# Decay masks, Gram products and triangular inverse of a gated DeltaNet in compact 64x64 blocks, with the transposed inverse updated by a product of its own

## The chip, the cores and the metric

The kernel runs on one core of a Trainium2 chip. The metric is the device time of one execution in microseconds (us); the median of three runs is compared.

## The reference, cut to what matters

One encoder layer on 1024 positions of width 1024, all in float32: an input projection; sliding-window attention with sinks (branch A); a gated DeltaNet with four heads of 128 (branch B, the recurrent one); a gated merge, an output projection, a layer norm, and a feed-forward part of 4096 with a second layer norm. The change touches this part of branch B, which works in chunks of 64 positions:

```python
g = cumsum(g)                                          # per chunk
decay = exp(where(tril, g[:, None] - g[None, :], -inf))
m_low = where(strict, (k_beta @ k.T) * decay, 0.0)     # 64x64 per chunk
t_inv = triangular_solve(eye + m_low, eye)             # (I + M)^-1
u, w = t_inv @ v_beta, t_inv @ (k_beta * exp(g))
a_intra = (q @ k.T) * decay
# then a scan over the chunks with u, w, a_intra
```

## The kernel before, in words

Positions lie in eight tiles of 128, each of two chunks of 64, and four heads. `step(t, a, n, p)` is one pass of a software pipeline, written out by hand for every engine: it does the attention and the scan of tile `t` (functions `b_...`), the 64x64 algebra of the next tile `a` (`a_trn` to `a_u`), and the first half of the tile after it, `n` (`a_grow`, `a_trq`, `a_trk`, `a_trv`). There are nine passes: the first has no `t`, the eighth no `n`, the ninth neither `a` nor `n`. Each engine executes its instructions in the order written; semaphores tie the engines together.

Branch B for one tile, before: TensorE spreads the cumulative gates over the rows of a bank (`a_grow`), VectorE subtracts the column's gate (`a_d`), in full 128x128 per head, although only the two diagonal 64x64 blocks are used. `a_eargs` adds two masks of 128x128 (0 or a huge number), ScalarE takes the exponentials (`a_exps`). TensorE makes the Gram products of keys with keys (`a_kk`) and with queries (`a_kq`), 128x128 per head; `a_m` multiplies by decay and beta.

The inverse of the unit lower triangular matrix is built in six levels. Level 0 is I minus the masked subdiagonal, transposed by `a_t1`. Level l (1 to 5): VectorE masks M to the blocks of this level (`ml`, in `a_ml`), TensorE multiplies it with the inverse so far (`a_y`), VectorE copies the result (`ys`, in `a_ys`), TensorE multiplies with the inverse `tb` (`a_u`), VectorE subtracts (`a_r`). To have the inverse in the other orientation for the next level, ScalarE copies `rinv` into a block-diagonal 128x128 tile `rb`, TensorE transposes it (`a_tr`), ScalarE copies the result to `tb`. `rinv` holds 64 columns per head, the two chunks stacked on the partitions; `ml`, `rb` and `tb` are 128x128 per head.

Between these groups TensorE works on the gate projections: `fill(n)` issues the next n matmuls (L1610, 512 columns) of two weight blocks, 96 in all per step. The list `full` says how many stand in each gap. GpSimd splits the next weight block into two parts (L654, L657) when a block of 48 is done, and does the rotary embedding of the next tile once the second `b_scores` of the step are out. VectorE's order around the second level is: `a_ys(1)`, `a_r(1)`, `a_d(n)`, `b_prob(t,1)`, `b_on(t)` (the output norm, with an inverse root by Newton steps on tiny tiles), `a_ys(2)`. TensorE's is: `b_scores(t,1)`, fills, `a_y(1)`, fills, `a_u(1)`, `a_grow(n)`, fills, `a_y(2)`, fills, `a_tr(1)`, fills, `a_u(2)`.

Of the kernel before, what the change touches and what calls it, by code (L numbers as in the profile page):

```python
# [29 lines left out]
ALU = mybir.AluOpType  # L30
# [44 lines left out]
C_ID, C_UB, C_MU, C_ML, C_LV, C_ONE = 0, 1, 2, 3, 4, 10  # L75
NC = 11
# [8 lines left out]
def constants():  # L85
# [3 lines left out]
    c = np.zeros((P, NC, P), np.float32)  # L89
    c[:, C_ID] = np.eye(P)  # L90
    c[:, C_UB] = same & (i[:, None] <= i[None, :])
    c[:, C_MU] = np.where(same & (i[:, None] <= i[None, :]), 0.0, -BIG)
    c[:, C_ML] = np.where(same & (i[:, None] > i[None, :]), 0.0, BIG)
    for l in range(6):
        b = 1 << l
        r, q = i[:, None] // b, i[None, :] // b
        c[:, C_LV + l] = same & (r % 2 == 1) & (q == r - 1)
    c[:, C_ONE] = 1.0
# [11 lines left out]
def hybrid_block(nc, A, out):  # L110
    with ExitStack() as ctx:
# [69 lines left out]
        for p in range(2):  # L181
# [3 lines left out]
            att.append(worka(f"att{p}", 512, [P, NH, P]))  # L185
            kdec.append(worka(f"kdec{p}", 512, [P, NH, P]))
        kt = worka("kt", 512, [P, NH, P])
        dnt = worka("dnt", 1536, [P, 3 * NH, P])
        dd = worka("dd", 512, [P, NH, P])
# [4 lines left out]
        mm_ = worka("mm", 512, [P, NH, P])  # L194
        ml = worka("ml", 512, [P, NH, P])
        rb = worka("rb", 512, [P, NH, P])
        tb = worka("tb", 512, [P, NH, P])
# [37 lines left out]
        cst = at("cst", 200, [P, NC, P])  # L235
# [39 lines left out]
        ident = cst[:, C_ID, :]  # L275
# [57 lines left out]
        m_ok = sem("m_ok")  # L333
        at_ok = sem("at_ok")
# [3 lines left out]
        ml_ok = sem("ml_ok")  # L338
        y_mm = sem("y_mm")
        ys_ok = sem("ys_ok")  # L340
        rb_ok = sem("rb_ok")
        u_mm = sem("u_mm")
        rt_mm = sem("rt_mm")
# [93 lines left out]
        def _(sp):  # L437
# [55 lines left out]
            for dst, name in ((cst[:, :, :], "cst"), (G[:, :, G_MASK:NV], "mask"), (convw[:, :, :], "convw"), (sink[:, :], "sink"),  # L493
                              (alog[:, :], "alog"), (dtb[:, :], "dtb"), (dnw[:, :], "dnw")):
                sp.dma_start(dst, A[name]).then_inc(c_in, 16)
# [234 lines left out]
        def _(act):  # L730
# [114 lines left out]
            def a_exps(t):  # L845
                act.wait_ge(earg_ok, t + 1)
                act.activation(qeg[:, :, :], qeg[:, :, :], ACT.Exp)
                act.activation(qn[:, :, :], qn[:, :, :], ACT.Exp, scale=-1.0).then_inc(e_ok, 1)

            def a_t1(t, p):  # L850

                act.wait_ge(t1_mm, t + 1)
                cp(rinv[p][0:CH, :, :], A0h[0:CH, :, 0:CH])
# [1150 lines left out]
```

## Time and profile before

| | before |
|---|---|
| median of 3 runs | 1563.8 us (1559.16 to 1565.53) |
| the profiled execution | 1561.26 us, span 1559.1 us |
| TensorE (PE) busy | 1506.5 us, 97% |
| weight loads (PEld) | 1252.7 us, 80% |
| VectorE (DVE) | 860.0 us, 55% |
| ScalarE (ACT) | 505.1 us, 32% |
| GpSimd (POOL) | 330.5 us, 21% |
| mean granted TensorE clock | 0.989 |

The span runs from the first to the last instruction. Busy times overlap. An fp32 matmul with fp32 operands appears as two records, a fill (operands rounded to fp32r) as one; a matmul's duration contains the pipeline, so the pace is read from one start to the next. The granted clock is 1.00 at the full level and about 0.5 at the lower one.

### The profile page before, as it was taken

To read this page: it belongs to the slowest core of one execution; us is meant where nothing else is said; L and a number is where in the kernel's file an instruction comes from. 1 tells how busy PE (TensorE), PEld (TensorE's weight loads), DVE (VectorE), ACT (ScalarE), POOL (GpSimd) and SP (SyncE) were. 2 spreads that over 40 slices of the span, in tenths; PEclk is the share of its full clock that TensorE was granted. 3 is DMA by queue.
4 is the path that set the end of the run, shared out by engine and by line. 5 is a ranking of instruction groups with operands and counts; after the bars stand their busy time and mean duration, and the time that the engine had idled before them with its cause. 6 is when DMAs were issued, how large, how long until landed. Compare 5 with 4: busy or idle time off the path is not lost.

```text
span 1559.1 us, 20461 instructions
## 1 busy us (share of the span) xinstructions
PE 1506.5 (97%) x7542; PEld 1252.7 (80%) x7542; DVE 860.0 (55%) x1559; ACT 505.1 (32%) x1146; POOL 330.5 (21%) x345
## 2 busy tenths in 40 slices
PE   8999999999999999999999899999999999999996
PEld 7888888788787788777888778888888888888885
DVE  3555325656666665546436843333333467777778
ACT  3221225444444443334311322121221244444540
POOL 3666424303322231324573000000000000000000
PEclk9999999999999999999999999999999999999998
DMA  7232432331232122113461234543344276565422
GB/s 211 70 106 94 145 125 75 99 89 45 84 87 85 54 78 80 46 60 129 172 253 41 81 115 162 176 154 130 149 149 162 85 247 222 155 190 167 136 74 108
DMA packets 103957, 190.58 MB, mean 122 GB/s; under 512 B 10640, under 2 KB 50640, under 8 KB 101584
## 3 DMA queue, kind: packets, MB, share of 16 engines
q1 hardware_dynamic: 94960, 170.24, 33.6%
q10 hardware_dynamic: 8928, 19.40, 3.2%
q8 instruction: 45, 0.74, 0.2%
q14 instruction: 24, 0.20, 0.0%
HBM read 131.87 MB, written 57.74 MB: 122 GB/s over the span
## 4 chain that ended last, share of the span: by engine, by line
PE 85%; DVE 11%; issue 2%; ACT 1%; SPq 1%; DMA 0%; ACTq 0%; DVEq 0%
PE ps L1545 14%; PE ps L1546 14%; PE ps L1547 14%; PE ps L1610 10%; PE ps L1939 6%; PE ps L1938 6%; PE ps L1937 6%; PE ps L1618 3%; PE ps L1687 2%; PE ps L1676 1%; PE ps L1747 1%; PE ps L1750 1%; PE ps L1739 1%; PE ps L1728 1%; PE ps L1701 1%
## 5 line engine op out<-in xcount | busy, mean ns | idle before, releaser
L1545 PE MATMUL ps<-x,slh 128*128 128x512 f32 x512 | 199.4, 390 | 2.3 <-DVE x L1377 1.8
L1547 PE MATMUL ps<-x,sll 128*128 128x512 f32 x512 | 199.2, 389 | 0.0
L1546 PE MATMUL ps<-x,slh 128*128 128x512 f32 x512 | 199.2, 389 | 0.0
L657 POOL TENSOR_TENSOR ring2l<-raw,ring2h 128x256 fp32r<-128x256 f32 x180 | 173.7, 995 | 3.6
L1937 PE MATMUL ps<-thi,shi 128*128 128x512 f32 x416 | 161.8, 389 | 0.0
L1938 PE MATMUL ps<-tlow,shi 128*128 128x512 f32 x416 | 161.8, 389 | 0.0
L1939 PE MATMUL ps<-thi,slow 128*128 128x512 f32 x416 | 161.8, 389 | 0.0
L1416 DVE TENSOR_TENSOR hq<-hq 128x512 f32<-128x512 f32 x64 | 44.3, 692 | 208.2 <-ACT hq L1004 208.2
L1004 ACT ACTIVATE hq<-ps 128x512 f32<-128x512 f32 x64 | 38.3, 598 | 274.8 <-PE ps L1547 274.8
L1610 PE MATMUL ps<-xh,ring2h 128*128 128x512 f32 x304 | 127.2, 418 | 0.0
L1610 PE MATMUL ps<-xh,ring2l 128*128 128x512 f32 x304 | 123.7, 407 | 0.0
L654 POOL CAST ring2h<-raw 128x1024 fp32r<-128x1024 f32 x45 | 47.8, 1062 | 357.5 <-PE ps L1610 213.4
L1610 PE MATMUL ps<-xl,ring2h 128*128 128x512 f32 x304 | 123.4, 406 | 0.0
L1545 PEld LDWEIGHTS ps<-x,slh 128*128 128x128 f32 x512 | 96.1, 188 | 22.5 <-issue 2.0
L1547 PEld LDWEIGHTS ps<-x,sll 128*128 128x128 f32 x512 | 96.1, 188 | 20.1
L1545 PE MATMUL ps<-xh,ring2h 128*128 128x512 f32 x288 | 112.2, 390 | 0.0
L1546 PE MATMUL ps<-xl,ring2h 128*128 128x512 f32 x288 | 112.1, 389 | 0.0
L1547 PE MATMUL ps<-xh,ring2l 128*128 128x512 f32 x288 | 112.0, 389 | 0.0
L1546 PEld LDWEIGHTS ps<-x,slh 128*128 128x128 f32 x512 | 96.1, 188 | 19.8
L1450 DVE TENSOR_TENSOR tlow<-b,thi 128x512 fp32r<-128x512 f32 x104 | 71.9, 692 | 59.0 <-ACT thi L731 58.9
L731 ACT ACTIVATE thi<-b 128x512 fp32r<-128x512 f32 x104 | 65.6, 630 | 111.8 <-PE ps L1939 111.8
L1937 PEld LDWEIGHTS ps<-thi,shi 128*128 128x128 f32 x416 | 78.1, 188 | 16.3
(261 smaller groups left out, 2899.4 us busy)
## 6 DMA issues: line engine op xcount, KB each, us to landing
raw<-in_wblk SPq DMA_DIRECT2D x55, 512.0 KB, 3.5
sraw<-hpark SPq DMA_DIRECT2D x104, 256.0 KB, 2.8
hpark<-hq SPq DMA_DIRECT2D x16, 1024.0 KB, 4.8
b<-in_wblk SPq DMA_DIRECT2D x64, 256.0 KB, 3.5
wraw<-in_wblk SPq DMA_DIRECT2D x30, 512.0 KB, 3.4
park<-ub ACTq DMA_DIRECT2D x50, 256.0 KB, 2.0
hpark<-hq SPq DMA_DIRECT2D x16, 768.0 KB, 4.2
park<-cout ACTq DMA_DIRECT2D x12, 512.0 KB, 2.6
```

What stands on the lines that cost most here:

```text
L654: pool.tensor_copy(hi[:, :, :], src).then_inc(w_hi, 1)
L657: ins = pool.tensor_tensor(lo[:, k:k + 2, :], src[:, k:k + 2, :], hi[:, k:k + 2, :].bitcast(F32), ALU.subtract)
L731: cp = lambda o_, i_: act.activation(o_, i_, ACT.Copy)
L1450: tt(tlow[m][:, :], src[:, :], thi[m][:, :].bitcast(F32), ALU.subtract).then_inc(ltl_ok if last else tl_ok, 1)
L1545: mm(outp, lh, rh, start=start, stop=False)
L1546: mm(outp, lh, rl, start=False, stop=False)
L1547: return mm(outp, ll, rh, start=False, stop=stop)
L1610: ins = mm(ps[h][:, :], w, x_, start=(r == 0), stop=(r == 23))
L1618: last = pe.transpose(bank[:, h, :], src(h), ident)
L1937: mm(outp, shi[s][:, ts], thi[m][:, :], start=first, stop=False, skip_group_check=True)
L1938: mm(outp, shi[s][:, ts], tlow[m][:, :], start=False, stop=False, skip_group_check=True)
L1939: return mm(outp, slow[s][:, ts], thi[m][:, :], start=False, stop=final, skip_group_check=True)
```

## The change

- Masks, decays and M are kept as [128, heads, 64]: the two chunks of a tile stacked on the partitions, 64 columns each. The constants shrink accordingly (`M_MU`, `M_ML`, `M_ID`, `M_L0` to level 5).
- `a_d` makes the difference in two half-partition operations and adds both masks (`eml`, `emu`); these additions move from `a_eargs` to it, the exponentials move behind `a_eg`. A new `a_ee` multiplies the decay by beta, and by the level-0 mask.
- `a_kk` and `a_kq` are 64x64 products per chunk; their keys are read from `kq`, and the tile `kt` is gone.
- The matrix M is used unmasked in `a_y`; the level's mask is applied to the result in `a_ys`.
- `rb`, `a_tr`, `a_rb` and `a_tb` are gone. The transposed inverse is updated by its own product (in `a_u`, to `ut_mm`) and a subtraction on VectorE (in `a_r`), with two buffers `tb`.
- The fill list changes with the gaps; it still sums to 96.

```diff
-C_ID, C_UB, C_MU, C_ML, C_LV, C_ONE = 0, 1, 2, 3, 4, 10
-NC = 11
+M_MU, M_ML, M_ID, M_L0 = 0, 1, 2, 3
+NM = 9
+NCOL = 3 * P + NM * CH
...
+        half = lambda bank, i: bank[:, i * NH * CH:(i + 1) * NH * CH].rearrange("p (h c) -> p h c", h=NH)
+        chunks = (slice(0, CH), slice(CH, P))
...
             def a_kt_qt(t, p):
                 act.wait_ge(tkn_mm, t + 1)
-                cp(kt[:, :, :], A1h)
+                cp(kq[p][:, :, 0:4:3, :], A1[:, :].rearrange("p (h c i) -> p h c i", h=NH, c=2))
                 act.wait_ge(tqn_mm, t + 1)
                 cp(qt[:, :, :], A0h).then_inc(qt_ok, 1)
-                cp(kq[p][:, :, 0, :], A1h[:, :, 0:CH])
-                cp(kq[p][:, :, 3, :], A1h[:, :, CH:P]).then_inc(kt_ok, 1)
...
             def a_exps(t):
                 act.wait_ge(earg_ok, t + 1)
-                act.activation(qeg[:, :, :], qeg[:, :, :], ACT.Exp)
-                act.activation(qn[:, :, :], qn[:, :, :], ACT.Exp, scale=-1.0).then_inc(e_ok, 1)
+                act.activation(eml[:, :, :], eml[:, :, :], ACT.Exp, scale=-1.0)
+                act.activation(emu[:, :, :], emu[:, :, :], ACT.Exp).then_inc(e_ok, 1)
...
-            def a_rb(t, l, p):
-
-                act.wait_ge(r_ok, 4 * t + l)
-                cp(rb[0:CH, :, 0:CH], rinv[p][0:CH, :, :])
-                cp(rb[CH:P, :, CH:P], rinv[p][CH:P, :, :]).then_inc(rb_ok, 1)
-
-            def a_tb(t, l):
-                act.wait_ge(rt_mm, 4 * t + l)
-                cp(tb[:, :, :], A1h).then_inc(tb_ok, 1)
...
             def a_d(t, p):
                 dve.wait_ge(grow_mm, t + 1)
-                tt(dd[:, :, :], C1h, bc(sc(p, G_CUM), P), ALU.subtract).then_inc(d_ok, 1)
+                for r in chunks:
+                    ins = tt(dd[r, :, :], C1h[r, :, r], bc(gs[p][r, G_CUM:G_CUM + NH], CH), ALU.subtract)
+                ins.then_inc(d_ok, 1)
+                dve.wait_ge(d_ok, t + 1)
+                tt(eml[:, :, :], dd[:, :, :], bh(msk(M_ML)), ALU.add)
+                tt(emu[:, :, :], dd[:, :, :], bh(msk(M_MU)), ALU.add).then_inc(earg_ok, 1)
+
+            def a_ee(t, p):
+
+                dve.wait_ge(e_ok, t + 1)
+                tt(eml[:, :, :], eml[:, :, :], bc(sc(p, G_BETA), CH), ALU.mult).then_inc(ee_ok, 1)
+                dve.wait_ge(ee_ok, 2 * t + 1)
+                tt(em0[:, :, :], eml[:, :, :], bh(msk(M_L0)), ALU.mult).then_inc(ee_ok, 1)
...
-                dve.wait_ge(tqn_mm, t + 1)
-                tt(qn[:, :, :], dd[:, :, :], bh(cst[:, C_ML, :]), ALU.add)
-                dve.wait_ge(qegt_ok, t + 1)
-                tt(qeg[:, :, :], dd[:, :, :], bh(cst[:, C_MU, :]), ALU.add).then_inc(earg_ok, 1)
...
+                dve.wait_ge(ee_ok, 2 * t + 2)
+                tt(ml[:, :, :], half(A0, 0), em0[:, :, :], ALU.mult).then_inc(m_ok, 1)
+                tt(mm_[:, :, :], half(A0, 0), eml[:, :, :], ALU.mult).then_inc(m_ok, 1)
+                dve.wait_ge(m_ok, 2 * t + 1)
+                tt(tb[0][:, :, :], bh(msk(M_ID)), ml[:, :, :], ALU.subtract).then_inc(t1_ok, 1)
                 dve.wait_ge(kq_mm, t + 1)
...
             def a_ys(t, l):
                 dve.wait_ge(y_mm, 5 * t + l)
-                dve.tensor_copy(ys[:, :, :], A0[:, 0:NH * CH].rearrange("p (h c) -> p h c", h=NH)).then_inc(ys_ok, 1)
+                tt(ys[:, :, :], half(A0, 0), bh(msk(M_L0 + l)), ALU.mult).then_inc(ys_ok, 1)
+
+            def a_r(t, l, p):
                 if l < 5:
-                    a_ml(t, l + 1)
-
-            def a_r(t, l, p):
+                    dve.wait_ge(ut_mm, 4 * t + l)
+                    dve.wait_ge(t1_ok, t + 1)
+                    tt(tb[l % 2][:, :, :], tb[(l - 1) % 2][:, :, :], half(A0, 0), ALU.subtract).then_inc(tb_ok, 1)
                 dve.wait_ge(u_mm, 5 * t + l)
...
             def a_kk(t, p):
                 pe.wait_ge(qt_ok, t + 1)
                 for h in range(NH):
-                    last = mm(A0h[:, h, :], kt[:, h, :], kt[:, h, :], start=True, stop=True)
+                    for c, r in enumerate(chunks):
+                        last = mm(half(A0, 0)[r, h, :], kq[p][:, h, 3 * c, :], kq[p][:, h, 3 * c, :], start=True, stop=True)
                 last.then_inc(kk_mm, 1)
...
+            def blocks(outp, lhs, rhs):
+
+                for h in range(NH):
+                    for r in chunks:
+                        last = mm(outp[r, h, :], lhs[r, h, :], rhs[r, h, :], start=True, stop=True)
+                return last
...
-                for h in range(NH):
-                    last = mm(A0[:, h * CH:(h + 1) * CH], ml[:, h, :], rinv[p][:, h, :], start=True, stop=True)
-                last.then_inc(y_mm, 1)
+                pe.sem_inc(waited, 1)
+                blocks(half(A0, 0), mm_, rinv[p]).then_inc(y_mm, 1)
...
-                for h in range(NH):
-                    last = mm(A1[:, h * CH:(h + 1) * CH], tb[:, h, :], ys[:, h, :], start=True, stop=True)
-                last.then_inc(u_mm, 1)
-
-            def a_tr(t, l):
-
-                pe.wait_ge(rb_ok, 4 * t + l)
-                trans(A1h, lambda h: rb[:, h, :]).then_inc(rt_mm, 1)
+                pe.sem_inc(waited, 1)
+                if l < 5:
+                    blocks(half(A0, 0), ys, tb[(l - 1) % 2]).then_inc(ut_mm, 1)
+                blocks(half(A1, 0), tb[(l - 1) % 2], ys).then_inc(u_mm, 1)
...
-            full = [6, 4, 8, 6, 4, 6, 5, 6, 6, 8, 4, 3, 4, 4, 4, 5, 5, 4, 4]
+            full = [5, 5, 8, 8, 6, 7, 6, 5, 6, 6, 5, 5, 6, 5, 5, 8]
```

## Rows read from the trace of the kernel before

**Rows 1.** The page, busy us, share of the span, instructions:
```profile
PE 1506.5 (97%) x7542; PEld 1252.7 (80%) x7542; DVE 860.0 (55%) x1559; ACT 505.1 (32%) x1146; POOL 330.5 (21%) x345
```

**Rows 2.** TensorE's timeline, a steady step: start us, us, instruction, [idle before]:
```profile
442.12 1.11 PE L1728 MATMUL ps<-st,kq 128*128 128x128 f32 x8
...
445.99 0.40 PE L1610 MATMUL ps<-xh,ring2l 128*128 128x512 f32 x1
446.32 1.08 PE L1739 MATMUL ps<-xs,rinv 64*64 64x128 f32 x8
447.33 1.16 PE L1655 MATMUL ps<-kt 128*128 128x128 f32 x8
...
458.12 0.65 PE L1713 MATMUL ps<-prt,vch 128*64 128x256 f32 x4
458.70 0.50 PE L1610 MATMUL ps<-xh,ring2h 128*128 128x512 f32 x1
...
463.24 0.47 PE L1610 MATMUL ps<-xl,ring2h 128*128 128x512 f32 x1
...
464.47 0.39 PE L1610 MATMUL ps<-xh,ring2h 128*128 128x512 f32 x1
...
465.51 0.48 PE L1610 MATMUL ps<-xl,ring2h 128*128 128x512 f32 x1
465.83 0.39 PE L1610 MATMUL ps<-xh,ring2l 128*128 128x512 f32 x1
...
468.56 0.65 PE L1618 MATMUL ps<-cst,gs 128*128 128x128 f32 x4 [0.39 <-ACT gs L731]
...
474.77 0.39 PE L1610 MATMUL ps<-xl,ring2h 128*128 128x512 f32 x1
477.50 1.10 PE L1687 MATMUL ps<-ys,tb 128*128 128x64 f32 x8 [2.35 <-DVE ys L1214]
...
496.67 1.13 PE L1728 MATMUL ps<-st,kq 128*128 128x128 f32 x8
```

**Rows 3.** TensorE's waits, whole span: us in total, times, longest us:
```profile
PE ps L1687 <- DVE ys L1214: 17.7, 8, 3.4
...
PE ps L1618 <- DVE tb L1205: 0.9, 1, 0.9
```

**Rows 4.** VectorE's timeline in the same step:
```profile
469.25 0.69 DVE L1163 TENSOR_TENSOR dd<-ps,gs 128x512 f32<-128x512 f32 x1 [0.62 <-PE ps L1618]
...
472.35 0.16 DVE L1080 TENSOR_TENSOR nwv<-nwv,ssb 128x4 f32<-128x4 f32 x1
472.55 0.94 DVE L1081 SCALAR_TENSOR_TENSOR nwv<-nwv 128x4 f32<-128x4 f32 x1
...
477.04 0.41 DVE L1214 COPY ys<-ps 128x256 f32<-128x256 f32 x1
477.38 0.67 DVE L1210 TENSOR_TENSOR ml<-mm,cst 128x512 f32<-128x512 f32 x1
```

**Rows 5.** GpSimd's timeline in the same step:
```profile
473.55 2.80 POOL L657 TENSOR_TENSOR ring2l<-raw,ring2h 128x256 fp32r<-128x256 f32 x4
```

**Rows 6.** Weight loads of two lines: ns min/median/max, first and last start us:
```profile
L1676 PEld LDWEIGHTS ps<-rinv,ml x320: 186/192/333, 246.6 to 658.3; 128*128 128x128 f32 x160
...
L1739 PEld LDWEIGHTS ps<-xs,rinv x128: 129/133/133, 277.9 to 678.0; 64*64 64x64 f32 x128
```

**Rows 7.** Stretches: length, engines' busy us (instructions), granted clock, DMA share, GB/s:
```profile
309.10:316.00 6.90, 6.90 (x30) 6.51 (x30) 0.91 (x2) 3.81 (x19) 0.00 (x0) 0.51 0.25 78
...
367.20:370.60 3.40, 3.40 (x19) 3.40 (x18) 0.57 (x2) 0.96 (x3) 0.00 (x0) 0.51 0.38 137
...
640.20:647.10 6.90, 5.94 (x24) 5.55 (x24) 1.93 (x4) 1.43 (x3) 0.00 (x0) 0.51 0.25 76
```

**Rows 8.** TensorE's timeline, the first matmuls of two earlier steps:
```profile
273.66 1.11 PE L1728 MATMUL ps<-st,kq 128*128 128x128 f32 x8
...
331.42 0.78 PE L1728 MATMUL ps<-st,kq 128*128 128x128 f32 x5
```

More of the change, by code:

```diff
@@ L88, in constants @@
     same = (i[:, None] // CH) == (i[None, :] // CH)
[L89 to L98, printed above, removed]
+    r, q = i[:, None] % CH, np.arange(CH)[None, :]
+    m = np.zeros((P, NM, CH), np.float32)
+    m[:, M_MU] = np.where(r <= q, 0.0, -BIG)
+    m[:, M_ML] = np.where(r > q, 0.0, BIG)
+    m[:, M_ID] = r == q
+    m[:, M_L0] = (r % 2 == 1) & (q == r - 1)
+    for l in range(1, 6):
+        m[:, M_L0 + l] = ((q >> l) % 2 == 1) & ((r >> l) == (q >> l) - 1)
+    c = np.concatenate([np.eye(P), same & (i[:, None] <= i[None, :]), np.ones((P, P)), m.reshape(P, NM * CH)], 1).astype(np.float32)
     inv = (np.float32(10000.0) ** (-np.arange(0, HD, 2, dtype=np.float32) / np.float32(HD))).astype(np.float32)
@@ L897, in step @@
                 if t is not None: b_exps(t, 0)
-                if a is not None: a_exps(a)
                 if t is not None: b_pt(t, 0)
@@ L1301, in step @@
                 if a is not None: a_ys(a, 5)
+                if n is not None: a_ee(n, 1 - p)
                 if n is not None: a_vb(n, 1 - p)
@@ L1309, in _ @@
             a_kn(0, 0)
+            a_ee(0, 0)
             a_vb(0, 0)
@@ L1654, in a_kk @@
                 for h in range(NH):
-                    last = mm(A0h[:, h, :], kt[:, h, :], kt[:, h, :], start=True, stop=True)
+                    for c, r in enumerate(chunks):
+                        last = mm(half(A0, 0)[r, h, :], kq[p][:, h, 3 * c, :], kq[p][:, h, 3 * c, :], start=True, stop=True)
                 last.then_inc(kk_mm, 1)
             def a_kq(t, p):
-                pe.wait_ge(kt_ok, t + 1)
+                pe.wait_ge(qt_ok, t + 1)
                 for h in range(NH):
-                    last = mm(A1h[:, h, :], kt[:, h, :], qt[:, h, :], start=True, stop=True)
+                    for c, r in enumerate(chunks):
+                        last = mm(half(A1, 0)[r, h, :], kq[p][:, h, 3 * c, :], qt[:, h, r], start=True, stop=True)
                 last.then_inc(kq_mm, 1)
@@ L1665, in a_t1 @@
                 pe.wait_ge(t1_ok, t + 1)
-                trans(A0h, lambda h: tb[:, h, :]).then_inc(t1_mm, 1)
+                pe.wait_ge(m_ok, 2 * t + 2)
+                pe.sem_inc(waited, 1)
+                for h in range(NH):
+                    for r in chunks:
+                        last = mm(half(A0, 1)[r, h, :], tb[0][r, h, :], ident[r, r], start=True, stop=True)
+                last.then_inc(t1_mm, 1)
+            def blocks(outp, lhs, rhs):
+                for h in range(NH):
+                    for r in chunks:
+                        last = mm(outp[r, h, :], lhs[r, h, :], rhs[r, h, :], start=True, stop=True)
+                return last
             def a_y(t, l, p):
-                pe.wait_ge(ml_ok, 5 * t + l)
                 if l == 1:
+                    pe.wait_ge(m_ok, 2 * t + 2)
                     pe.wait_ge(r0_ok, t + 1)
                 else:
+                    pe.wait_ge(tb_ok, 4 * t + (l - 1))
                     pe.wait_ge(r_ok, 4 * t + (l - 1))
-                for h in range(NH):
-                    last = mm(A0[:, h * CH:(h + 1) * CH], ml[:, h, :], rinv[p][:, h, :], start=True, stop=True)
-                last.then_inc(y_mm, 1)
+                pe.sem_inc(waited, 1)
+                blocks(half(A0, 0), mm_, rinv[p]).then_inc(y_mm, 1)
             def a_u(t, l, p):
@@ L1749, in b_ds @@
                 for h in range(NH):
-                    last = mm((O0h, C0h)[c][other, h, :], att[p][r, h, r], vn[r, h, :], start=False, stop=(h == NH - 1), skip_group_check=True)
+                    last = mm((O0h, C0h)[c][other, h, :], att[p][r, h, :], vn[r, h, :], start=False, stop=(h == NH - 1), skip_group_check=True)
                 last.then_inc(o_mm, 1)
@@ L1786, in step @@
                 fill(f[8])
-                if a is not None: a_tr(a, 1)
-                fill(f[9])
                 if a is not None: a_u(a, 2, p)
```

84 lines of the change are left out of this document (28 added, 56 removed).

## The prediction

> **What bounds the kernel now.** I read the page first: TensorE is busy 97% of the span [rows 1], VectorE 55%, so only two things can move the end, TensorE's own work and its waits. The change touches 220 to 700 us, where attention, the recurrent branch and the gate projections are interleaved in eight tiles of work (nine passes of `step`). There I read TensorE's timeline of one steady step [rows 2]: it starts at 442.12 and the next at 496.67, so 54.55 us. The fills (L1610 matmuls of 512 columns, 96 a step) follow each other at 0.23 us. TensorE stands idle once in earnest: the fill at 474.77 is done by about 475.0 and the second inverse level's `a_u` starts at 477.50, having waited 2.35 us for VectorE's `ys`. All waits of this kind make 17.7 us, eight of them, the longest 3.4 [rows 3]: one in each of the seven steps that have both branches, and a trifle. A short stop stands in the same stretch: `a_grow` waits 0.39 us for ScalarE's `gs` [rows 2].
>
> The last view is VectorE's timeline between `a_grow` and the second `ys` [rows 4]. VectorE works without a gap from `dd` at 469.25 to `ys` at 477.04: the softmax of the second chunk and the whole output norm (`b_prob`, `b_on`) stand in its order ahead of `a_ys(2)`. Some of these tiny operations take 0.94 us where their neighbour takes 0.16; they fall into GpSimd's split of the weights [rows 5]. So a step is two pieces: from the end of `b_scores(t,1)` (fill at 463.24) to `a_u(2)` at 477.50, 14.26 us, set by VectorE's chain, and the other 40.29 us, set by TensorE's work.
>
> **The prices on TensorE.** An fp32 matmul is two passes. With 128 weight columns a pass costs 0.11 us whether 128 or 64 columns move: between the fills at 464.47 and 465.51 lie one fill and the 8 passes of `a_y` (64 moving), 0.81 us for them [rows 2]; the weight load sets the pace. A load of 64 columns takes 133 ns against 192 [rows 6], 0.06 less, so a load of 64 columns holds the array about 0.055 us, and with 64 moving columns a pass should cost 0.055. The new blocks double the number of passes (two chunks in place of one masked 128x128). The question is whether the two chunks' passes run side by side. The nearest row says yes: `b_pv` (L1713) puts two 64-column halves of the array to work, 4 passes of 256 moving columns; one behind the other they would take 4 x 0.21 = 0.85 us, and the next fill starts 0.58 after the first [rows 2].
>
> Rows also show a toll for changing the array's shape. From a fill to the 64x64 matmuls of `b_vn` it is 0.33 us (445.99 to 446.32) against 0.23. The 8 passes of `b_vn` need 8 x 0.109 = 0.87, but the next group starts after 1.01 (447.33). The fill after L1713 needs 0.34 to its successor. So a paired `a_y` costs 0.09 (in) + 0.44 (8 paired passes, the first one late) + 0.15 (last start to the next group) + 0.09 (next fill late) = 0.77, against 0.90 now (fill 464.47 to fill 465.83, less two fills). Per step:
> - `a_y`: 0.13 less each, five times.
> - `a_u` with the new product for the transposed inverse: 0.77 + 0.44 = 1.21, against `a_u` 0.90 and the transposes of `rb` 0.44 = 1.34: 0.13 less, four times; the fifth, without the product, 0.13 less.
> - `a_kk`, `a_kq`: each follows a 64-row group, so the toll in is paid already: 0.32 less each.
> - `a_t1`: twice 8 half-sized passes for 4 transposes of 0.11, and it stays in the shape of `b_ds`: nothing.
> Together 1.95 us. If tolls vanished it would be near 4; if the pairs did not overlap, each group of 8 paired passes would cost 0.44 more (rival B).
>
> **The moves of the fills.** The fill list keeps 96. From `b_scores(t,1)` to `a_u(2)` it now has 7+6+5+6 = 24 against 6+5+6+6+8 = 31, and one transpose group leaves this stretch. The stretch is set by VectorE, so what leaves it shortens nothing there, but 7 x 0.23 = 1.6 us of fills now lengthen the other piece, where TensorE sets the pace.
>
> **VectorE's chain.** In this chain `a_d` grows from one operation of 0.60 us to four: two half-partition subtractions and the two mask additions that stood in `a_eargs`. An operation of 256 elements takes 0.41 and the next one starts 0.34 after it, at 477.38 [rows 4], so 1.45: 0.85 more. GpSimd is in its rope work there; two all-SBUF operations could be held as the row of 0.94 was, 0 to 0.8 more in all; I take 0.3, as only some of the neighbours are held. `ys` with a mask stays at 0.41. What the change takes from VectorE (the 512-element `ml` masks, `mm`, `att`, `qn`, `qeg`, about 5 us a step) lies ahead of `b_scores(t,1)` or behind `ys`, where VectorE waits for TensorE anyway. `a_ee` stands before `vb`, with 1.8 us of fills after `a_u(5)` as cover. ScalarE loses `rb`, `tb` and half of the exponentials; nobody on the chain waits for them, as `gs` still comes after the exponentials of chunk 1. The additional updates of the transposed inverse (0.4 us) precede `r` and end before `a_grow` has its result, as `a_grow` still waits for `gs`. The exponentials moved behind `a_eg` wait for the additions of `a_d`, and what is behind them on ScalarE (a 512-column eviction, `prt`) is needed only after `a_u(2)`.
>
> So the chain piece is 14.26 + 0.85 + 0.3 = 15.4. The other is 40.29 + 1.6 - 1.56 (the 1.95 less the three 0.13 of `a_y` 1, 2 and `a_u` 1, which lie inside the chain) = 40.3. Step: 55.7, +1.2. TensorE's wait at `a_u(2)`: inside the chain stand 5.5 us of fills, 2.7 of `y`, `u`, `y` and 0.4 of `a_grow`, 8.7 in all, so it idles 6.7 us, of it some 6.3 in one piece before `a_u(2)`, where it was 2.35 to 2.5.
> Six steps at +1.2: +7.2. The step without a next tile has no `a_d`: 1.6 - 1.56, nothing. The first step has no attention and no scan: it has no long wait; it gains 1.3 + 0.1 of work and its stop before `a_t1` (0.9 [rows 3]): -2.3. The last step and the smaller constants' transfer: nothing. Sum +4.9 us.
>
> **The clock.** The granted clock falls to 0.51 (the 1.2 GHz level) for 6.9, 3.4 and 6.9 us in this stage [rows 7], each time right behind or in one of the seven waits at `a_u(2)`, the longest among them; four of these waits passed without a fall. The step with the first fall is 331.42 - 273.66 = 57.76 long against 54.55 [rows 2, 8]: 3.2 us lost for 6.9 us of it, so 1.6 for 3.4, and some 2.8 for the third, which begins inside its wait. Behind a wait of 6 us I expect a fall in each of seven steps; part of it will lie in the idle time, so 2.5 us each, 17.5, less 7.6 that the three cost now: +9.9. Bounds: 0 (as often as now) and 7 x 3.2 - 7.6 = +15.
>
> Sum: +14.8 us on the profiled execution's own 1561.3 (span 1559.1) = 1576.1. That execution lies 2.5 us under the median of 1563.8, so 1578 for a median.
>
> **Rivals.**
> A, the forecast: pairs overlap, the wait grows, the clock falls more often: 1572 to 1588. 45%.
> D, as A, but the clock falls no more often than now: 1563.8 + 4.9 = 1568.7 (1563 to 1571). For it: four of the waits now pass without a fall. Against: the longest did not. 20%.
> B, the pairs do not overlap. For it: no row shows two 64-row tiles writing one PSUM bank together; `b_pv`'s two use the same rows and other columns. Nor does a row show passes issued faster than 0.055 us for long. Outside the chain that costs 0.24 for `kk`, `kq`, 3 x 0.31 for `y`, 3 x 0.76 for `u`, 0.31 for the last `u`, 0.44 for `t1` and the fills' 1.6: +5.8; in the chain +0.5 for a later `a_grow`, +1.15 as before: +7.4 a step, +55 in all with the first and the seventh, and +10 of clock: 1629 (1600 to 1640). 22%. The Trainium skill's page "TensorEngine Tiling (Array Packing)" states in its Restrictions and Gotchas that different row tiles cannot access the same PSUM bank at the same time; by that rule B's time comes out. No row of this profile tests it. The page "TensorE: Matmul & The Clock Gate" (Wait — 56ns, not 53.3ns?) names about 62 ns of sequencer time per matmul with hardware decode off; 16 passes would be 0.99 us, an estimate by that page, near B as well.
> C, faster: the hold-ups by GpSimd leave VectorE's chain. The split starts when 48 fills are done and its 2.8 us cost the norm about 2.2 us in rows such as the 0.94. Were it to run elsewhere, the chain would be 13.2 us, the step -1.0, the waits about 4 us, and the sum -2.3 - 6: 1555.5, or 1550 with fewer falls. It decides from a chain of 13.4 us on. Against it: the 48th fill now comes right behind `a_grow`, the split then waits for the rope work, and still meets the norm. 13%.
>
> Faster by over 0.5% (under 1556; 0.5% is about what a measurement of this kernel can tell from no change): C, 0.13. Within: D, 0.20. Slower: A and B, 0.67. The range 1556 to 1618 takes in D, A, the edge of C and the start of B.
>
> **What would show it.** In the new profile: idle before `a_u` some 6 us in each steady step, released by `ys`; step lengths of 55.7 plus what the clock costs; `a_y` groups of 16 passes taking 0.6 us from first start to the next group (1.0 in B); falls of the clock behind every such wait; `a_d` four operations over 1.4 us. The prediction is wrong if the wait before `a_u(2)` is under 4 us, if the pairs take 1.0 us, or if the time between fills is longer somewhere else, for instance before `a_u(1)`.

## The result and the profile after

The changed kernel takes 1579.9 us (median of 4 runs, 1579.27 to 1581.23), the kernel before 1564.14 us (4 runs, 1559.16 to 1565.53): ratio 1.0116, 95% interval 1.0093 to 1.0139, so it is slower. The medians lie 15.8 us apart; by the ratio and its interval it would be 18 us (14.5 to 22). The forecast was 1578.0. The profiled execution of after took 1581.23 us, with a span of 1579.4 and a mean granted clock of 0.977 (before 0.989); its span is 20.3 us longer than that of before.

The page's busy line and the line of TensorE's instruction queue, after:

```profile
PE 1499.2 (95%) x8790; PEld 1224.8 (78%) x8790; DVE 840.6 (53%) x1550; ACT 446.5 (28%) x1024; POOL 329.1 (21%) x345
...
q8 instruction: 70, 1.15, 0.3%
```

The same queue line of the page before:

```profile
q8 instruction: 45, 0.74, 0.2%
```

Against [rows 1] TensorE does 7 us less, with 1248 more records, and the kernel is longer: TensorE's idle time grew by 28 us, from 52.6 to 80.2. The instruction queue moves 70 pieces of code where it moved 45; this stood in no step of the prediction.

TensorE's waits after, us in total, times, longest:

```profile
PE ps L1661 <- DVE ys L1191: 43.8, 8, 6.3
...
PE ps L1720 <- issue: 4.8, 2, 2.5
```

The wait for `ys` was 17.7 us [rows 3]; it is 43.8 in the same eight places. The second row is new: TensorE sits idle twice before the first matmuls of a step (`b_ks`) and nothing in the profile holds it.

TensorE's timeline after, a step that starts behind such a stop, and the start of the next:

```profile
387.00 0.39 PE L1592 MATMUL ps<-xh,ring2l 128*128 128x512 f32 x1
389.91 1.13 PE L1720 MATMUL ps<-st,kq 128*128 128x128 f32 x8 [2.52 <-issue]
...
409.10 0.76 PE L1742 MATMUL ps<-vn,att 64*64 64x128 f32 x5
409.60 0.27 PE L1654 MATMUL ps<-cst,tb 64*64 64x64 f32 x2
409.70 0.27 PE L1742 MATMUL ps<-vn,att 64*64 64x128 f32 x1
409.70 0.28 PE L1654 MATMUL ps<-cst,tb 64*64 64x64 f32 x4
...
410.21 1.16 PE L1693 MATMUL ps<-kr,qb 128*128 128x128 f32 x8
...
412.60 0.40 PE L1592 MATMUL ps<-xh,ring2l 128*128 128x512 f32 x1
412.92 0.68 PE L1661 MATMUL ps<-rinv,mm 64*64 64x64 f32 x16
413.54 0.50 PE L1592 MATMUL ps<-xh,ring2h 128*128 128x512 f32 x1
413.87 0.39 PE L1592 MATMUL ps<-xl,ring2h 128*128 128x512 f32 x1
...
415.12 0.68 PE L1661 MATMUL ps<-tb,ys 64*64 64x64 f32 x16
415.63 0.63 PE L1661 MATMUL ps<-ys,tb 64*64 64x64 f32 x16
416.44 0.65 PE L1600 MATMUL ps<-cst,gs 128*128 128x128 f32 x4 [0.17 <-ACT gs L729]
...
420.07 0.39 PE L1592 MATMUL ps<-xl,ring2h 128*128 128x512 f32 x1
426.75 1.12 PE L1661 MATMUL ps<-tb,ys 64*64 64x64 f32 x16 [6.30 <-DVE ys L1191]
...
448.19 1.05 PE L1720 MATMUL ps<-st,kq 128*128 128x128 f32 x8
```

This step is 448.19 - 389.91 = 58.28 us long, against 54.55 [rows 2]. The group of 16 passes of `a_y` takes 0.62 us (412.92 to 413.54): the pairs overlap. Before `a_u(2)` TensorE waits 6.30 us. The sixteen passes of `a_t1` (L1654) lie among those of L1742 and take hardly any time of their own.

VectorE's timeline in the same step, from `a_d` to the second `ys` (its counterpart is [rows 4]):

```profile
417.12 0.86 DVE L1141 TENSOR_TENSOR dd<-ps,gs 64x256 f32<-64x256 f32 x2 [0.39 <-PE ps L1600]
418.02 0.90 DVE L1144 TENSOR_TENSOR eml<-dd,cst 128x256 f32<-128x256 f32 x1
418.84 0.41 DVE L1145 TENSOR_TENSOR emu<-dd,cst 128x256 f32<-128x256 f32 x1
419.18 0.99 DVE L1217 TENSOR_TENSOR ses<-ses,ssum 128x4 f32<-128x4 f32 x1
...
420.42 1.09 DVE L1219 TENSOR_TENSOR pr<-pr,srd 128x512 f32<-128x512 f32 x1
421.43 0.68 DVE L1240 TENSOR_SCALAR ssb<-ssb 128x4 f32<-128x4 f32 x1
422.15 0.65 DVE L1055 TENSOR_SCALAR nwv<-ssb 128x4 int32<-128x4 int32 x1
...
423.51 0.16 DVE L1057 TENSOR_TENSOR nwv<-nwu 128x4 f32<-128x4 f32 x1
...
426.20 0.41 DVE L1191 TENSOR_TENSOR ys<-ps,cst 128x256 f32<-128x256 f32 x1
```

GpSimd's timeline in the same stretch:

```profile
415.72 2.91 POOL L684 TENSOR_TENSOR qb<-qraw,qsw 64x256 f32<-64x256 f32 x4
419.05 1.10 POOL L652 CAST ring2h<-raw 128x1024 fp32r<-128x1024 f32 x1 [0.42 <-POOL qb L684]
420.23 3.21 POOL L655 TENSOR_TENSOR ring2l<-raw,ring2h 128x256 fp32r<-128x256 f32 x4
```

VectorE is again without a gap from `dd` to `ys`. An addition of 256 elements takes 0.90 where its neighbour takes 0.41, a tiny operation 0.65 to 0.99 where the later ones take 0.16, and each of the long ones starts while one of GpSimd's operations runs; the neighbour of 0.41 starts at 418.84, between two of them (418.63 to 419.05).

Two stretches behind the wait before `a_u(2)`, laid out as [rows 7]:

```profile
425.60:432.30 6.70, 5.55 (x47) 5.27 (x48) 1.85 (x4) 2.24 (x14) 0.00 (x0) 0.50 0.12 49
541.60:551.70 10.10, 6.09 (x48) 5.71 (x49) 4.38 (x14) 2.77 (x17) 0.71 (x2) 0.50 0.18 52
```

The clock is at its lower level (1.2 GHz, shown as 0.50) for all of both. There are seven such stretches in this part of the program, 6.8 us each but for one of 10.2, and each begins inside the wait before `a_u(2)`, 1.0 to 4.0 us ahead of its end; before there were three, two of them right behind the wait.

The seven steps that have both branches, from one first `b_ks` to the next, us. "Chain" runs from the first fill after `b_scores(t,1)` to `a_u(2)`, "other" is the rest, "low" the time at the lower clock:

| step | before | chain | other | low | after | chain | other | low |
|---|---|---|---|---|---|---|---|---|
| 1 | 57.76 | 14.27 | 43.49 | 6.8 | 57.54 | 15.63 | 41.91 | 6.8 |
| 2 | 56.17 | 14.27 | 41.90 | 3.4 | 60.45 | 15.62 | 44.82 | 6.8 |
| 3 | 54.53 | 14.27 | 40.26 | 0 | 58.28 | 15.63 | 42.65 | 6.8 |
| 4 | 54.54 | 14.27 | 40.27 | 0 | 60.58 | 15.62 | 44.95 | 6.8 |
| 5 | 54.52 | 14.27 | 40.25 | 0 | 58.57 | 15.63 | 42.94 | 10.2 |
| 6 | 54.51 | 14.27 | 40.24 | 0 | 58.25 | 15.62 | 42.63 | 6.8 |
| 7 | 56.09 | 14.36 | 41.73 | 6.8 | 54.62 | 14.40 | 40.22 | 6.8 |

The seven steps are 20.2 us longer in sum; the stage starts 1.7 us earlier (271.93 for 273.66 [rows 8]), and all that follows is 1.8 us longer: 20.3, the difference of the spans. Steps 2 and 4 end with the stops of 2.5 and 2.3 us put down to "issue". TensorE's program holds steps 1 to 6 of the table as a loop of three rounds of two steps, and these are the two places where the loop jumps back. The branch instruction itself lasts 4.3 and 4.1 us in the trace of after and 0.2 in that of before.

### The profile page after: what moved, and what is told of

Read it like the earlier page. It is cut to its first block, busy times and chain, and to the rows that moved or that the text cites. A ratio compares the mean times of both kernels' runs of the same rounds, so it can differ in the third digit from the quotient of the medians.

```text
span 1579.4 us, 22891 instructions
## 1 busy us (share of the span) xinstructions
PE 1499.2 (95%) x8790; PEld 1224.8 (78%) x8790; DVE 840.6 (53%) x1550; ACT 446.5 (28%) x1024; POOL 329.1 (21%) x345
## 4 chain that ended last, share of the span: by engine, by line
PE 85%; DVE 10%; issue 2%; ACT 1%; DMA 0%; ACTq 0%; DVEq 0%; SPq 0%
PE ps L1527 14%; PE ps L1528 14%; PE ps L1529 14%; PE ps L1592 12%; PE ps L1923 6%; PE ps L1922 6%; PE ps L1921 6%; PE ps L1661 3%; PE ps L1600 3%; PE ps L1538 1%; PE ps L1739 1%; PE ps L1731 1%; PE ps L1693 1%; PE ps L1742 1%; PE ps L1720 1%
## 5 line engine op out<-in xcount | busy, mean ns | idle before, releaser
L1592 PE MATMUL ps<-xh,ring2l 128*128 128x512 f32 x304 | 128.0, 421 | 0.0
L1529 PEld LDWEIGHTS ps<-x,sll 128*128 128x128 f32 x512 | 96.4, 188 | 20.3
L1529 PE MATMUL ps<-xh,ring2l 128*128 128x512 f32 x288 | 112.0, 389 | 0.0
L1528 PEld LDWEIGHTS ps<-x,slh 128*128 128x128 f32 x512 | 96.5, 189 | 19.9
L1922 PEld LDWEIGHTS ps<-tlow,shi 128*128 128x128 f32 x416 | 78.1, 188 | 16.3
```

The source lines that it names most:

```text
L1528: mm(outp, lh, rl, start=False, stop=False)
L1529: return mm(outp, ll, rh, start=False, stop=stop)
L1592: ins = mm(ps[h][:, :], w, x_, start=(r == 0), stop=(r == 23))
L1922: mm(outp, shi[s][:, ts], tlow[m][:, :], start=False, stop=False, skip_group_check=True)
```

## The experiments

The theory at this point had three parts: (1) the wait before `a_u(2)`, whose length VectorE sets, now takes in seven fills less of TensorE's work; (2) behind each such wait the clock falls; (3) the loop on TensorE, by the records of one round some 2056 instructions where it was some 1420, is loaded anew at each jump back. Rivals: that TensorE's new groups themselves are dearer (pairs side by side only in part), and that the stop at the jump has another cause than the loop's length. Ratios are to the kernel before, run on the same chip. The runs lie on several chips, so a difference from after is taken between the two ratios, of 1562 us.

**Seven fills back in the wait.** The fill list as the old one had it: 31 fills between `b_scores(t,1)` and `a_u(2)`.

```diff
-            full = [5, 5, 8, 8, 6, 7, 6, 5, 6, 6, 5, 5, 6, 5, 5, 8]
+            full = [5, 5, 7, 7, 5, 7, 6, 5, 13, 5, 5, 4, 5, 4, 5, 8]
```

> The changed kernel with only its fill list altered: 31 fills between the second scores and a_u(2) as before, not 24; seven fewer elsewhere. Theory (a chain of VectorE sets that stretch, TensorE's work sets the rest): the chain stays 15.6 us, the idle time before a_u(2) falls from 6.3 to 4.7 us, each step loses 1.6 us, some 10 us in all over the changed kernel's 1579.9, so about 1570, or a few us less if the clock falls less often. Rival (the wait is only displaced, another engine is as late elsewhere): the time stays within 3 us of 1579.9 and a new wait of 1 us or more shows.

Measured: 1566.89 us (10 runs), ratio 1.0034 (1.0022 to 1.0046), 13 us better than after. The chain is 15.73, and the interval from the last start before the wait to `a_u(2)` 5.23 where it was 6.69: seven fills at 0.23 are 1.6 us, and 1.46 left the wait. The clock still falls at all seven waits, but for 3.4 us only at four of them; it also falls twice for 3.4 us where the loop jumps back. So the fills' place was worth some 13 of the 15.8 to 18 us lost. It is part of the change as it stands, and not of its algebra.

**Twenty-two fills into the wait.**

```diff
+            full = [4, 4, 6, 6, 4, 7, 6, 5, 28, 3, 4, 3, 4, 3, 3, 6]
```

> The changed kernel with 46 fills between the second scores and a_u(2), 22 more than it has, taken from all other gaps. Theory: 22 x 0.23 = 5.0 us less idle per step, chain still 15.6 us, 7 steps: -35 us; no wait long enough for the clock to fall, -10 to -15 us more: 1530 to 1545. Rival (the fills elsewhere were cover that is needed): new waits for VectorE or ScalarE in the other stretch eat half or more of it: 1555 or above.

Measured: 1528.42 us (1526.6 to 1531.84), ratio 0.979 (0.9766 to 0.9813): 51 us under after, by the two ratios. TensorE's timeline of this kernel at the same place:

```profile
408.41 0.39 PE L1592 MATMUL ps<-xh,ring2h 128*128 128x512 f32 x1
410.11 0.68 PE L1661 MATMUL ps<-tb,ys 64*64 64x64 f32 x16 [1.32 <-DVE ys L1191]
```

The chain is still 15.62, so VectorE sets it as before; the undisturbed step is 50.51, 7.7 less than in after: 5.1 for 22 fills that now run inside the wait, the rest for the clock. No fall stands at any of the seven waits (mean 0.995). The group behind the wait ends 0.49 after its start here, 0.88 in after (426.75 to 427.63), where the clock was low. The stops at the two jumps are there still (2.21 and 3.84 us from start to start), and behind the longer one stands the only fall of the clock in the seven steps, 3.4 us from 480.2 on:

```profile
479.84 1.76 PE L1720 MATMUL ps<-st,kq 128*128 128x128 f32 x8 [3.45 <-issue]
```

The step that starts with it is 52.24 long against 50.51.

**The masks off the chain.** The two mask additions go behind the second `ys`, the exponentials later on ScalarE.

```diff
@@ ScalarE's order
                 if n is not None: a_eg(n)
-                if n is not None: a_exps(n)
...
                 if n is not None: a_squares_k(n)
+                if n is not None: a_exps(n)
...
@@ VectorE's order
                 if a is not None: a_r(a, 2, p)
+                if n is not None: a_masks(n)
                 if a is not None: a_ys(a, 3)
```

> The changed kernel with the two mask additions of a_d moved behind a_r(2) on VectorE, and their exponentials behind the squares on ScalarE. Theory: the additions cost the chain 0.85 us and some holding up by GpSimd; the chain falls from 15.6 to 14.4 to 14.8 us, six steps, so -5 to -7 us: about 1574. Rival (the growth of the chain comes from elsewhere, such as GpSimd's split meeting more of the norm's operations): the chain stays above 15.3 and the time within 2 us of 1579.9.

Measured: 1572.93 us (1572.46 to 1574.54), ratio 1.0073 (1.0053 to 1.0092), 6.7 us better. The chain falls by 0.70 to 14.93, the interval at `a_u(2)` by as much to 5.99. The two additions took 1.16 us from start to start (418.02 to 419.18), so 0.46 came back: the operations that moved up into their place were held by GpSimd instead. Not all of the 6.7 is the chain's: six steps at 0.70 are 4.2, and the two stops at the jumps happen to be 1.1 us shorter here, with a loop as long as before:

```profile
PE ps L1725 <- issue: 3.7, 2, 2.2
```

**No loop on TensorE.** The three rounds are written out; nothing else changes.

```diff
-            with pe.Fori(0, NT // 2 - 1) as i:
+            for i in range(NT // 2 - 1):
```

> The changed kernel with the three rounds of the loop over steps written out on TensorE (no branch back). In the changed kernel's trace the branch takes 4.3 us and TensorE idles 2.9 and 2.7 us behind it, with code transfers around it, which the kernel before doesn't have. Theory (the longer loop no longer stays in the instruction memory, the branch target is loaded anew): both idle times vanish, -5.2 us, about 1575. Rival (the idle time at the start of a round is a wait for data, as for a_done or the state): both stay, the time stays within 2 us of 1579.9.

Measured: 1575.21 us (1574.78 to 1575.76), ratio 1.0086 (1.0067 to 1.0105), 4.7 better. Both stops are gone; at the place of the first the timeline reads

```profile
387.55 0.39 PE L1592 MATMUL ps<-xh,ring2l 128*128 128x512 f32 x1
387.78 0.94 PE L1720 MATMUL ps<-st,kq 128*128 128x128 f32 x7
```

0.23 from the fill to `b_ks`, 2.91 in after. The chain stays 15.63. The queue still moves 65 pieces of code, with no stop anywhere in the steps, so it is not the loading as such that costs: the stops belong to the jump. The next two runs ask whether its length is what matters.

**The loop 56 instructions shorter.** This kernel leaves seven of the eight products of `a_kq` out, so that the loop has some 2000 instructions.

```diff
             def a_kq(t, p):
...
-                for h in range(NH):
-                    for c, r in enumerate(chunks):
+                for h in range(1):
+                    for c, r in enumerate(chunks[:1]):
```

> The changed kernel, but a_kq issues one of its eight matmuls (the other seven blocks of a_intra are left out, so the output is not the reference's): 28 instructions less per step, 56 less per round of TensorE's loop, which has about 2056 by the count of its records. Theory (the round is just too long to stay in the instruction memory; the kernel before has 1420 and is not reloaded): with about 2000 the branch back takes 0.2 us, no code transfers between the rounds, both idle times of 2.7 us vanish; -5.4 us, and 6 x 0.35 us less work: about 1572. Rival 1 (it must be well below that, as the memory also holds what follows): the idle times stay, about 1578. Rival 2 (length has nothing to do with it): the same.

Measured: 1573.95 us (1572.99 to 1575.82), ratio 1.0076 (1.0051 to 1.0101). Its row of waits:

```profile
PE ps L1720 <- issue: 3.0, 2, 1.5
```

The stops stay, 1.5 us each, and 67 pieces of code are moved: the expectation that they vanish failed, 2000 is still too long. Whether they shrink with the length is open, as the kernels with the full loop have 3.7 to 5.3 in sum.

**The loop 448 instructions shorter.** Here seven of eight products are left out in `a_y`, `a_u` and the transposed update of levels 3 to 5; some 1608 instructions remain.

```diff
-                for h in range(NH):
-                    for r in chunks:
+                for h in range(1 if few else NH):
+                    for r in chunks[:1] if few else chunks:
                         last = mm(outp[r, h, :], lhs[r, h, :], rhs[r, h, :], start=True, stop=True)
```

> The changed kernel, but each group of blocks at levels 3 to 5 issues one matmul of eight (the other blocks of the inverse are left out, so the output is not the reference's): about 1608 instructions per round of TensorE's loop, against 2056, 2000 with the first cut and 1420 in the kernel before. Theory (the loop must fit into the instruction memory with what is loaded ahead): no code transfers between the rounds, the branch back takes 0.2 us, no idle time at the start of the rounds. Rival (the limit is lower still, or it is not the length): idle times of 1 to 2.5 us remain. The time itself also falls by the work left out, about 8 groups of 0.4 us in each of 8 steps.

Measured: 1551.59 us (one run). No row "issue" is among TensorE's waits, steps 1 to 6 are all 54.6 to 54.8 long, and the queue's line is back where it was:

```profile
q8 instruction: 46, 0.75, 0.2%
```

So length decides, and the limit lies between 1608 and 2000 instructions.

The Trainium skill's page "Runtime: NRT & Kernel Launch" (Instruction fetch mechanics) gives TensorE room for 2048 instructions, loaded in pieces of 256, and warns that a taken branch to a place that isn't held makes the engine wait for a load; 2056 instructions are over that, and the 2000 could be too, as a loop seldom begins on a piece's edge (that last step is argued, not measured). The same section says that only two pieces are held; the loops of 1420 and 1608 instructions, which jump back without a load or a stop, speak against that here.

**The two chunks one behind the other.** The same matmuls, ordered by chunk, then head.

```diff
-                for h in range(NH):
-                    for r in chunks:
+                for r in chunks:
+                    for h in range(NH):
                         last = mm(outp[r, h, :], lhs[r, h, :], rhs[r, h, :], start=True, stop=True)
```

> The changed kernel with the matmuls of each group in another order: all heads of the first chunk, then all heads of the second, where the changed kernel alternates the chunks. Theory (alternating matmuls lie in different quarters of the array and run side by side, with 0.055 us per pass of 64 columns): side by side is lost, each group of 16 passes takes 0.44 us more, 0.44 x 3 in y 3 to 5, 2 x 0.44 x 3 in u 2 to 4, 0.44 in the last u, 0.88 for kk and kq, 0.44 for t1: about 5.7 us a step outside the chain, plus 0.4 in it: +6.1 x 7 and 4 in the first step: about 1627. Rival (the engine reorders the matmuls of a group, so the order in which they are written does not matter): within 10 us of 1579.9.

Measured: 1608.3 us (1606.0 to 1608.66), ratio 1.0289 (1.0264 to 1.0314), 27 us over after. TensorE's timeline:

```profile
441.15 0.36 PE L1661 MATMUL ps<-ys,tb 64*64 64x64 f32 x1
441.25 0.31 PE L1661 MATMUL ps<-tb,ys 64*64 64x64 f32 x1
441.31 0.31 PE L1661 MATMUL ps<-ys,tb 64*64 64x64 f32 x1
...
446.82 0.96 PE L1661 MATMUL ps<-rinv,mm 64*64 64x64 f32 x16
447.71 0.65 PE L1705 MATMUL ps<-prt,vch 128*64 128x256 f32 x4
```

Sixteen passes take 0.89 here (446.82 to 447.71), 0.056 a pass, against 0.62 side by side. So the alternation of the two row halves is what makes them overlap, and rival B's forecast of 1.0 for a group was near what passes cost without it. The expectation put the price at 0.44 a group and the kernel near 1627, which was too much: the group costs 0.28 more. At the seam of two products the passes of one are mixed with those of the other, so that a half already free starts on what comes next.

**The kernel before, with its wait filled.** The old algebra with twelve fills more in the last gap before `a_u(2)`.

```diff
-            full = [6, 4, 8, 6, 4, 6, 5, 6, 6, 8, 4, 3, 4, 4, 4, 5, 5, 4, 4]
+            full = [5, 4, 7, 5, 4, 6, 5, 6, 6, 20, 3, 3, 3, 3, 3, 4, 4, 3, 2]
```

> The kernel before with only its fill list altered: 12 more fills between the second scores and a_u(2) (43 of 96), to see what the same remedy gives without the change. Theory (the same chain of VectorE bounds that stretch, 14.3 us): the wait of 2.35 to 2.5 us vanishes, the step becomes 14.3 + 40.3 - 2.8 = about 51.8, seven steps give -17 to -19 us, the clock's falls (7.6 us) go too: 1536 to 1542. The changed kernel with its wait filled stands at 1528, so the compact blocks would then be worth 8 to 14 us. Rival (the compact blocks are worth nothing once both are filled): 1528 or below.

Measured: 1541.6 us (1541.03 to 1542.84), ratio 0.9866 (0.9843 to 0.9889). No wait before `a_u(2)` over 1 us is left, steps are 52.63, the clock 0.993. The expectation had steps of 51.8: with their fills gone, the gaps before `a_u(3)` and `a_u(5)` are 0.2 and 0.5 us longer than the matmuls in them need, the second for ScalarE's `tb`.

**After, with the wait filled and no loop.** The list of the second experiment and the loop written out together.

> The two remedies together: fills moved into the wait (28 behind a_y(2)) and TensorE's rounds written out. Theory (the two are separate): 1528.4 less the 4.7 to 6.0 us of the idle times behind the branch: 1523. Rival (in the filled kernel the branch's idle time hides another wait, such as for GpSimd's weights): 1526 or above.

Measured: 1521.7 us (1520.29 to 1524.0), ratio 0.9739 (0.9714 to 0.9765); steps 50.45, chain 15.57. It ran on the same chip as the one above and is 19.9 us faster. That is what the change is worth with the wait filled in both: 2.2 us a step, although its VectorE chain is the longer one (15.57; in the old algebra 14.27, the stretch of 14.48 with its wait filled being set by TensorE's own work) and still makes TensorE wait 1.3 us a step. The 20 us is a figure between these two lists, neither of which is the best for its kernel: the old one loses 0.7 us a step before `a_u(3)` and `a_u(5)`, the new one the 1.3. Of the 20.2 us between the two profiled spans 16.2 lie in the seven steps, 2.5 ahead of them, and 1.4 behind them, where the clock was low for 21.0 us in the one and 17.1 in the other.

**The same, with the masks moved.** The third experiment's move and a fill list with 48 fills in the chain.

```diff
+            full = [4, 4, 6, 6, 4, 7, 6, 5, 30, 3, 3, 3, 3, 3, 3, 6]
```

> Fills in the wait (now 30 behind a_y(2)), TensorE's rounds written out, and the mask additions moved off the chain. Theory (all three are separate and the chain still ends last by 1.7 us): the chain falls by the 0.7 us that the move gave alone, two more fills stand in it: 50.45 - 1.15 = 49.3 us a step, six steps and a little in the seventh: 1521.7 - 7 = about 1515. Rival (the fills taken elsewhere open a wait there): 1519 or above.

Measured: 1513.59 us (1512.87 to 1514.15), ratio 0.9683 (0.9666 to 0.9699), the fastest of all: 50 us under before, 68 under after by the ratios. Steps are 49.08, the stretch to `a_u(2)` 14.63 (now set by TensorE's own work), no wait for `ys` is left among TensorE's waits, and the clock doesn't fall in any of the seven steps.

**GpSimd's rope work delayed.** Rival C by itself: GpSimd may start the rotary embedding, and the split that follows, only after the second `ys`.

```diff
                     pool.wait_ge(sc_mm, 2 * t)
+                    pool.wait_ge(ys_ok, 5 * t + 2)
```

> The changed kernel, but GpSimd begins the rotary work of the next tile only when a_ys(2) is out, and with it the split of the weights that follows in its order. Theory (GpSimd's work holds up VectorE's operations on the chain: by the rows 0.5 to 1.0 us at nine of them, some 5 us together): the chain falls from 15.6 to 10.6 to 11.5 us, the wait before a_u(2) from 6.3 to about 2 us, the clock falls less: -4.5 x 7 - 8 = about 1540. Rival 1 (these operations are slow for themselves): chain 15.6, no change. Rival 2 (the rotary work or the weights come too late for the next step): the chain is shorter, but a new wait at the next scores or fills takes it back, above 1560.

Measured: 1569.43 us (7 runs, 1567.0 to 1573.85), ratio 1.0046 (1.0029 to 1.0063), 11 better than after; about 1540 was expected. VectorE's timeline:

```profile
415.64 0.42 DVE L1145 TENSOR_TENSOR eml<-dd,cst 128x256 f32<-128x256 f32 x1
...
416.32 0.15 DVE L1218 TENSOR_TENSOR ses<-ses,ssum 128x4 f32<-128x4 f32 x1
...
417.33 0.16 DVE L1241 TENSOR_SCALAR ssb<-ssb 128x4 f32<-128x4 f32 x1
...
428.84 0.87 DVE L1158 TENSOR_SCALAR ssa<-ssa 128x8 f32<-128x8 f32 x1
...
430.57 0.65 DVE L1058 TENSOR_TENSOR nwt<-nwy 128x8 f32<-128x8 f32 x1
```

and GpSimd's and TensorE's:

```profile
428.65 1.04 POOL L652 CAST ring2h<-raw 128x1024 fp32r<-128x1024 f32 x1 [0.42 <-POOL qb L685]
429.77 2.80 POOL L655 TENSOR_TENSOR ring2l<-raw,ring2h 128x256 fp32r<-128x256 f32 x4
```

```profile
421.19 1.12 PE L1662 MATMUL ps<-tb,ys 64*64 64x64 f32 x16 [3.10 <-DVE ys L1192]
...
434.65 0.68 PE L1662 MATMUL ps<-rinv,mm 64*64 64x64 f32 x16 [1.44 <-DVE rinv L1202]
```

The chain is 12.20 instead of 15.63. From `dd` to the second `ys` every operation runs at its short time, 5.88 us instead of 9.08, so GpSimd holds VectorE for 3.2 us there; the other 0.24 is the stop of `a_grow` for `gs`, which is gone here. The wait at `a_u(2)` halves, to 3.1. But GpSimd's work now meets `a_norm`, whose tiny operations take 0.58 to 0.87 in their turn, and with them `a_r(3)` is late: a new wait before `a_y(4)`, at which TensorE sits idle 1.4 to 2.5 us in each of six steps (11.6 in all). The clock falls in each of these six steps, at the first wait, at the second or at both. The hold-up was moved, not removed, which leaves 11 us of gain.

## Why the prediction came out

The measured 1579.9 lies in the middle of the forecast's own case A (1572 to 1588); its wait, its chain, its step length and its falls of the clock were each found. What it left out is the stop at the loop's jump, below.

**The wait (right).** Forecast 6.3 us in one piece before `a_u(2)`, chain 15.4; measured 6.30 and 15.63. Of the chain's growth of 1.36 us, 0.85 was forecast as work and 0.3 as hold-up by GpSimd. With the short times of the run with delayed rope work as the measure, the work from `dd` to `ys` grew by 0.97 (4.91 to 5.88; two half operations of `dd` 0.89 for 0.60, the additions 0.35 and 0.33) and the hold-up by 0.32 (2.88 to 3.20). The prediction's 2.2 for before counted the split alone; the rotary work held `ses` and `pr` for another 0.7.

**TensorE's work (right, with one term off).** The other piece was forecast at 40.3 without falls of the clock. With 22 fills moved into the wait it is 34.89 in a step at full clock, and 22 x 0.23 = 5.06 back makes 39.95. The missing 0.35 is in the main `a_t1`: forecast at no gain, its sixteen passes now slip between those of L1742. From the start of that group to `b_scores(t,1)` it takes 1.11 us (409.10 to 410.21); before, the group and the four transposes took 1.01 and 0.50, one behind the other. A paired `a_y` costs 0.32 + 0.62 + 0.33 from fill to second fill, less two fills 0.81; 0.77 was forecast.

**The clock (right).** Forecast a fall in each of seven steps at 2.5 us. It fell in seven. Against 39.95 at full clock the other piece lost 2.0, 2.2, 2.7, 2.5, 3.0 and 2.7 us in steps 1 to 6 (the stops at the jumps taken out). They differ because only the part of a fall that lies outside the wait costs: in step 1 that is 4.2 us, in step 3 it is 5.6, and in step 1 of the kernel before, whose fall lay wholly behind the wait, it was 6.8 and cost 3.2. That is 0.46 to 0.48 us for each us. The forecast step of 55.7 + 2.5 = 58.2 measured 58.25 and 58.28 in steps 6 and 3. Rival D, that the clock would fall no more often, is out. With waits of 1.3 us and less none of the seven had a fall (the one fall there stands behind the stop of 3.45 us at the jump); with a wait of 4.8 us it fell seven times; the waits of 2.35 us before had a fall at two of six.

**Rival B** is out for this kernel: 0.62 a group, not 1.0. The run with the chunks one by one shows the price had they overlapped at the seams alone, 27 us, where B's working came to some 51 with 0.44 a group. By the rule of the page "TensorEngine Tiling (Array Packing)" of the Trainium skill (Restrictions and Gotchas), no two row tiles access one PSUM bank at the same time. In this trace two 64-row tiles write disjoint partitions of one bank by turns, in 0.039 us a pass where the ordered ones take 0.056, so sharing the bank did not keep them from overlapping; whether both write in the same instant no trace shows. The Trainium skill's page "TensorE: Matmul & The Clock Gate" (Wait — 56ns, not 53.3ns?) gives 62 ns per matmul for the case that hardware decode is off, which would make sixteen 0.99 us; the group's 0.62 does not agree with it, and which case this chip was in no run shows.

**Rival C** had the mechanism right and no lasting place for it: taken out of the chain, the hold-ups came back 12 us later, on `a_norm`, and the time was 1569, not its 1555.5.

**What the forecast lacked: the reload of the loop.** It counted the new passes as time only, never as instructions, and so had no term for a loop of 2056 of them. By its own list of what would show it wrong, "if the time between fills is longer somewhere else", this is such a place. It costs 2.7 and 2.5 us beyond the usual 0.23 in the profiled execution (5.2), and 4.7 by the runs without the loop. The sum was +14.8 and the profiled executions differ by 20.3 in span, so this term is nearly the whole of what was missed; the other parts' errors cancel: the stage's start gained 1.7, not 2.3; step 1 became 0.2 shorter where its terms made it 0.5 longer; step 7, forecast 0.3 shorter, became 1.5 shorter, as half of its time at the lower clock lay inside the wait; and what follows the stage is 1.8 longer. That last one is the clock again: the stretch behind the stage takes 899.1 to 899.6 us in the seven traces where the clock is low in it for 20.5 to 21.0 us, after and the refilled kernel before among them, 897.4 to 897.9 in the five with 17.1 to 17.8, before among them, and 896.5 in the one with 11.9. As the old algebra is in both groups, the new one is not what sets it; why the clock falls there once more or less no run shows. The medians differ by 15.8 only, since the profiled execution of after is the slowest of its four and that of before lies 2.9 under the median; by the medians the forecast is 1.9 us short, and a part of that agreement is luck.

**Where the gain went.** The new algebra does save TensorE time: some 20 us, as the two kernels with filled waits show. After as it stands gives it all back: its fill list takes seven fills out of a wait that VectorE's chain sets (13 us, with the clock), `a_d` makes that chain longer (6.7 us, with the clock, for the masks), and the loop became too long to jump back in without a stop (4.7). These three prices were each taken from after alone. They make 24 of the 36 us or so that lie between 20 faster and 16 slower; no run takes the other 12 apart.

## What to carry to other kernels

When work is taken off the busiest engine, read first what sets the pace at each wait; work moved out of a wait that another engine sets comes back at full price, and with it the clock's fall at a longer wait. Independent work placed inside the wait was worth more here than the saving: 22 matmuls moved in a list gave 51 us (in the old kernel 12 gave 21), the new algebra 20. Compare two algorithms only with the waits filled in both. Count a loop's instructions before and after a change that splits large operations into small ones.

## What the runs showed of the hardware that was not expected

- A loop of some 1608 TensorE instructions jumps back with no stop, one of 2000 stood 1.5 us and those of 2056 1.5 to 3.4 us at every jump, with code loaded throughout the loop; written out, the same steps load code all the time and don't stop. In kernels with filled waits the loop cost some 8 us (0.979 against 0.9739, on two chips), 1.7 of it for a fall of the clock behind one stop.
- A fall of the clock costs 0.46 to 0.48 us for each us at the lower level that lies outside a wait, and, by the same sums, nothing inside it.
- TensorE starts passes of a later group ahead of passes of an earlier one: L1654 among L1742 (409.60 to 409.94), and the two products of `a_u` at their seam. In both cases the two groups use different quarters of the array; that this is the condition is a reading, not shown.
- VectorE operations that read SBUF only are held while GpSimd works: 0.65 to 0.99 us for what takes 0.16, 3.2 us of a chain of 15.6. Operations that read PSUM were not: `dd` takes 0.86 for two beside GpSimd's `qb` in after and alone in the kernel with delayed rope work, and `osb` takes 0.69 in the kernel before while the split runs (473.55 to 476.35 [rows 5]):

```profile
475.73 0.69 DVE L1262 TENSOR_TENSOR osb<-ps,nwu 64x512 f32<-64x512 f32 x1
```
